# Three taps of a depthwise convolution as products on VectorE, added to TensorE's 28 taps

## What was changed

TensorE computes the first 28 taps (seven steps `q`). VectorE computes the last three taps and the bias for all four tiles into a new tile `late` (which lies where `sq`, `ysq` and part of `accx` lie): twelve products of 318 columns in each layer, nine ahead of the first softmax maximum and three behind it. `save_conv` moves from ScalarE to VectorE, as the sum of PSUM and `late`. The tap weights come through two more small loads and one more transpose in the first FFN.

```diff
-                def save_conv(ct):                      # on ScalarE
-                    act.wait_ge(conv_done, 4 * m + ct + 1)
-                    for src, dst, n in ((0, 0, SEQ), (SAMPLE_AT, SEQ, DEC)):
-                        last = act.activation(y[:, ct * T + dst:ct * T + dst + n], bank(5 + 2 * (ct % 2), lo=src, n=n),
-                                              ACT.Identity, bias=par[:, cvec(0, m, ct):cvec(0, m, ct) + 1])
-                    last.then_inc(yc_saved, 1)
...
+                def tap_product(ct, n):                 # on VectorE
+                    shifted = ext[:, ct, TAPS - 1 - n:TAPS - 1 - n + CO]
+                    w = par[:, last_tap(2 - n, m, ct):last_tap(2 - n, m, ct) + 1]
+                    if n == 0:
+                        ins_ = dve.tensor_scalar(late[:, ct, :], shifted, w, par[:, cvec(0, m, ct):cvec(0, m, ct) + 1],
+                                                 ALU.mult, ALU.add)
+                    else:
+                        dve.wait_ge(dve_chain, taps_at[ct])
+                        ins_ = dve.scalar_tensor_tensor(out=late[:, ct, :], in0=shifted, scalar=w, in1=late[:, ct, :],
+                                                        op0=ALU.mult, op1=ALU.add)
+                    ins_.then_inc(dve_chain, 1)
+                    n_chain[0] += 1
+                    taps_at[ct] = n_chain[0]
+
+                def save_conv(ct):
+                    dve.wait_ge(conv_done, 4 * m + ct + 1)
+                    dve.wait_ge(dve_chain, taps_at[ct])
+                    for src, dst, n in ((0, 0, SEQ), (SAMPLE_AT, SEQ, DEC)):
+                        last = dve.tensor_tensor(y[:, ct * T + dst:ct * T + dst + n], bank(5 + 2 * (ct % 2), lo=src, n=n),
+                                                 late[:, ct, src:src + n], ALU.add)
+                    last.then_inc(yc_saved, 1)
+
+                for n in range(3):
+                    for ct in range(3):
+                        tap_product(ct, n)
                 softmax_max(0)
+                for n in range(3):
+                    tap_product(3, n)
                 softmax_max(1)
...
                 softmax_norm(3)
+                save_conv(0)
                 softmax_max(4)
                 softmax_max(5)
                 softmax_norm(4)
+                save_conv(1)
...
                 softmax_norm(7)
+                save_conv(2)
                 save_odd(5)
                 softmax_max(8)
                 softmax_max(9)
                 softmax_norm(8)
                 softmax_norm(9)
+                save_conv(3)
...
-                    for q in range(TQ // 2 * half, TQ // 2 * (half + 1)):
+                    for q in range(4 * half, (4, TQ - 1)[half]):
                         for g in range(4):
                             last = pe.matmul(bank(b, slice(QUAD * g, QUAD * (g + 1)), n=CO),
                                              wconv[:, ct % 2, g * TQ + q, :],
-                                             rep[ct // 2][:, g, ct % 2, 4 * q:4 * q + CO], start=(q == 0), stop=(q == TQ - 1))
+                                             rep[ct // 2][:, g, ct % 2, 4 * q:4 * q + CO], start=(q == 0), stop=(q == TQ - 2))
```

More of the change, by code:

```diff
@@ L88, in cvec, with last_tap @@
     return 6 * DEPTH * KD + (n * DEPTH + l) * CT + ct
+def last_tap(j, l, ct):
+    return 120 + (l * 3 + j) * CT + ct
 def build(nc, ins, consts, outs):
@@ L118, in build @@
         cinv = sb("cinv", [P, T])
+        accx_at = at[0]
         accx = sb("accx", [P, T])
@@ L121, in build @@
         ysq = sb("ysq", [P, 2 * T])
+        acc_at = at[0]
+        late_taps_at = acc_at - CT * CO * 4
+        assert late_taps_at >= accx_at and late_taps_at % 32 == 0
         acc = sb("acc", [P, T])
@@ L140, in build @@
         sinT = sb("sinT", [P, T])
-        par = sb("par", [P, 120])
+        par = sb("par", [P, 120 + 3 * DEPTH * CT])
         tap4 = sb("tap4", [P, DEPTH * GROUPS * TQ])
@@ L202, in build @@
         prow = sb("prow", [120, P])
+        lastrow = sb("lastrow", [3 * DEPTH * CT, P])
         assert at[0] <= proj_at + V * T * 4
@@ L207, in build @@
         assert at[0] <= proj_at + 24 * T * 4
+        at[0] = late_taps_at
+        late = sb("late", [P, CT, CO])
+        assert at[0] <= acc_at
         at[0] = shared_a
@@ L409, in _ @@
                                      ins[name].rearrange("l (c p) -> (l c) p", p=P)).then_inc(par_in, 16)
+                    for l in range(DEPTH):
+                        r = 3 * CT * l
+                        sp.dma_start(lastrow[r:r + 3 * CT, :],
+                                     ins["conv_w"][l, TAPS - 3:TAPS, :].rearrange("j (c p) -> (j c) p", p=P)).then_inc(par_in, 16)
                 else:
@@ L550, in ffn @@
                     act.wait_ge(par_T, 2)
-                    act.activation(par[:], bank(4, n=120), ACT.Copy).then_inc(par_ready, 1)
+                    act.activation(par[:], bank(4, n=120 + 3 * DEPTH * CT), ACT.Copy).then_inc(par_ready, 1)
                     act.wait_ge(taps_T, 1)
@@ L778, in mixer @@
                 save_pT(0)
-                save_conv(0)
                 save_pT(1)
                 softmax_exp(4)
-                save_conv(1)
                 softmax_exp(5)
@@ L785, in mixer @@
                 softmax_exp(6)
-                save_conv(2)
                 softmax_exp(7)
@@ L791, in mixer @@
                 sqrt_table()
-                save_conv(3)
                 save_att_sample()
@@ L1221, in save_odd @@
                     dve.tensor_copy(pairT[:, n % 4, :], bank(1, n=384)).then_inc(oddT_ready, 1)
+                taps_at = {}
+                def tap_product(ct, n):
[21 more added lines that the diff above has]
+                        tap_product(ct, n)
                 softmax_max(0)
+                for n in range(3):
+                    tap_product(3, n)
                 softmax_max(1)
@@ L1583, in ffn @@
                 if f == 0:
-                    pe.wait_ge(par_in, 16 * 9)
-                    pe.transpose(bank(4, n=120), prow[:], ident[0:120, 0:120]).then_inc(par_T, 1)
+                    pe.wait_ge(par_in, 16 * (9 + DEPTH))
+                    pe.transpose(bank(4, n=120), prow[:], ident[0:120, 0:120])
+                    pe.transpose(bank(4, lo=120, n=3 * DEPTH * CT), lastrow[:],
+                                 ident[0:3 * DEPTH * CT, 0:3 * DEPTH * CT]).then_inc(par_T, 1)
                     pe.wait_ge(taps_in, 16 * TQ * DEPTH)
```

## What the kernel has to compute

```python
u = a * jax.nn.sigmoid(g)
ext = jnp.concatenate([hist, u], axis=1)          # 30 rows of history ahead of u
y = lax.conv_general_dilated(ext, conv_w[:, None, :], window_strides=(1,), padding='VALID',
        dimension_numbers=('NWC', 'WIO', 'NWC'), feature_group_count=C_CONV) + conv_b   # 31 taps, depthwise
y = jax.nn.silu(layer_norm(y, ln_g, ln_b))
```

## Baseline

| | |
|---|---|
| time, median of 3 runs | 1227.45 us |
| the profiled execution's own time | 1226.5 us |
| its span | 1224.7 us |
| granted TensorE clock, mean | 0.999 |
| TensorE matmul busy | 1212.2 us (99%) |
| VectorE busy | 799.1 us (65%) |
| ScalarE busy | 629.2 us (51%) |
| GpSimd busy | 144.4 us (12%) |
| chain that ended last, TensorE's share | 93% |
| convolution matmuls (line 1730) in 326 to 362 us, first layer | 256 records, 18.6 us summed |
| ScalarE's convolution saves (line 721), same stretch | 8 in 2.6 us |
| VectorE's two scalings of one softmax block (line 1207), at 354.84 us | 0.55 us |

### Its profile

One profiled execution on the slowest core, in us unless ns is written; L12 is line 12 of the kernel. 1 busy time (PEld: TensorE's weight loads), 2 busy tenths in 40 slices (PEclk: granted clock), 3 DMA queues, 4 the chain that ended last, 5 costly groups with the idle time before them and its releaser, 6 DMA issues.

```text
span 1224.7 us, 24595 instructions
## 1 busy us (share of the span) xinstructions
PE 1212.2 (99%) x9497; PEld 1157.7 (95%) x9497; DVE 799.1 (65%) x1470; ACT 629.2 (51%) x1057; POOL 144.4 (12%) x85
## 2 busy tenths in 40 slices
PE   9999999999999999999999999999999999999997
PEld 8999999979869999999999999998896799999997
DVE  6766654779566866654487665448985677666543
ACT  5544444545856644444454444435475765444442
POOL 3000010066610000000000000003564000000000
PEclk9999999999999999999999999999999999999999
DMA  7554555535904355544535455455376044545451
GB/s 218 182 171 164 168 169 163 179 110 153 243 31 134 107 196 171 170 154 164 165 104 198 151 167 182 157 169 182 99 199 181 2 162 157 186 163 167 150 171 41
DMA packets 189270, 189.84 MB, mean 155 GB/s; under 512 B 9530, under 2 KB 185130, under 8 KB 189198
## 3 DMA queue, kind: packets, MB, share of 16 engines
q1 hardware_dynamic: 188366, 188.26, 48.3%
q0 software_dynamic: 672, 0.51, 0.2%
q10 hardware_dynamic: 160, 0.07, 0.0%
HBM read 179.21 MB, written 3.93 MB: 150 GB/s over the span
## 4 chain that ended last, share of the span: by engine, by line
PE 93%; DVE 3%; issue 1%; ACT 1%; DMA 1%; ACTq 0%; DVEq 0%
PE ps L1395 26%; PE ps L1397 26%; PE ps L1396 26%; PE ps L1730 3%; PE ps L1474 1%; PE ps L1475 1%; PE ps L1478 1%; DMA raw<-in_ffn_w_up 1%; DVE upd L942 1%; PE ps L1406 1%; PE ps L1772 1%; DVE x L950 1%; ACT whi L487 1%; PE ps L1794 0%; DVE wlo L883 0%
## 5 line engine op out<-in xcount | busy, mean ns | idle before, releaser
L883 DVE TENSOR_TENSOR wlo<-raw,whi 128x1024 fp32r<-128x1024 f32 (+1 forms) x285 | 341.7, 1200 | 287.5 <-ACT whi L487 282.8
L1395 PE MATMUL ps<-hh,wlo 128*128 128x288 f32 x1768 | 525.9, 297 | 2.1 <-DVE wdiag L1136 1.1
L1396 PE MATMUL ps<-hl,whi 128*128 128x288 f32 x1768 | 521.6, 295 | 0.0
L1397 PE MATMUL ps<-hh,whi 128*128 128x288 f32 x1768 | 519.9, 294 | 0.0
L487 ACT ACTIVATE whi<-raw 128x1024 fp32r<-128x1024 f32 (+1 forms) x329 | 339.8, 1035 | 244.4 <-PE ps L1397 228.4
L1395 PEld LDWEIGHTS ps<-hh,wlo 128*128 128x128 f32 x1768 | 331.3, 187 | 5.7 <-DVE wlo L883 1.9
L1397 PEld LDWEIGHTS ps<-hh,whi 128*128 128x128 f32 x1768 | 332.9, 188 | 0.0
L1396 PEld LDWEIGHTS ps<-hl,whi 128*128 128x128 f32 x1768 | 331.9, 188 | 0.3
L1395 PE MATMUL ps<-ghi,wlo 128*128 128x288 f32 x704 | 208.5, 296 | 0.0
L1396 PE MATMUL ps<-glo,whi 128*128 128x288 f32 x704 | 207.7, 295 | 0.0
L1397 PE MATMUL ps<-ghi,whi 128*128 128x288 f32 x704 | 207.0, 294 | 0.0
(11 more groups left out here) (230 smaller groups left out, 1085.6 us busy)
## 6 DMA issues: line engine op xcount, KB each, us to landing
raw<-in_ffn_w_up SPq DMA_DIRECT2D x86, 1024.0 KB, 5.1
raw<-in_ffn_w_down SPq DMA_DIRECT2D x32, 1024.0 KB, 5.0
raw<-in_w_in SPq DMA_DIRECT2D x24, 1024.0 KB, 5.3
raw<-in_ffn_w_down SPq DMA_DIRECT2D x16, 768.0 KB, 4.2
raw<-in_w_out SPq DMA_DIRECT2D x8, 1024.0 KB, 5.9
rep<-ext SPq DMA_DIRECT2D x64, 86.5 KB, 3.9
raw<-in_ffn_w_up SPq DMA_DIRECT2D x4, 512.0 KB, 6.7
kc<-in_cache_k SPq DMA_DIRECT2D x2, 1024.0 KB, 8.2
```

The source lines that it names most:

```text
L883: dve.tensor_tensor(wlo[:, split_slot, 0:n, :], raw[:, raw_slot, 0:n, cols], whi[:, split_slot, 0:n, :].bitcast(F32), ALU.subtract).then_i ...
L1395: pe.matmul(out, wlo[:, slot, k, :], hi, start=start, stop=False)
L1396: pe.matmul(out, whi[:, slot, k, :], lo, start=False, stop=False)
L1397: return pe.matmul(out, whi[:, slot, k, :], hi, start=False, stop=stop)
```

## Measured

Run time went up by 1.0%.

The changed kernel takes 1239.52 us, the median of 4 runs (1238.29 to 1242.57), against 1227.40 us for the kernel before, the median of 4 runs here (1227.16 to 1228.05): a ratio of 1.0101, with a 95% interval of 1.0089 to 1.0113. It is 12.1 us slower. The execution that was profiled is the slowest of the four: 1242.57 us, span 1240.8 us.

The account below looks back on a forecast made before the run. The prediction took TensorE to bound the kernel where the change acts: 4.4 us won, less 0.4 (two layers' lag) and 0.3 (transpose, waits), gives 3.7 us and 1223.8 us, range 1222.3 to 1226.4 us.

Parts of the forecast that it names:

- their price on the path is near zero: VectorE ahead of the first softmax maxima: 5.1 us of products a layer fit into waits of 4.84 and 3.40 us.
- The size of the products: On VectorE, per layer: 0.43 us for a product of 318 columns, 5.1 us for twelve.
- the mask copy takes part of the first wait: VectorE's 4.84 us wait: part may be needed for the mask copy; the later slack should take what spills over.
- The strongest way to slower: Two VectorE stalls, 1.66 us each, in each layer's last saves and sums: 6.6 us, 1229.7 us; slower by over 0.2%: 0.07.
- The gain of 4.4 us: TensorE's convolution tiles, one step of eight removed: 0.55 us a tile, 2.2 us a layer, 4.4 us in all.
- both layers' lag: VectorE's chain into the convolution's mean comes about 2 us earlier instead of 2.2; 0.4 us for two layers.
- The 0.3 us put down for the extra transpose and its waits: First FFN's extra transpose, 0.2 us at most, plus slight growth of TensorE's 0.92 us wait: 0.3 us for transpose and waits.

## Afterwards

### Why the prediction was wrong

The forecast was 1223.8 us, faster; the kernel took 1239.52 us and is slower by 12.1 us.

**The main cause.** The twelve products of a layer put VectorE into the time in which GpSimd splits weights (it writes the low parts `wlo` of the streamed weights), and VectorE's instructions with all their tensors in SBUF were held there until a split ended. A product of 318 columns that takes 0.54 us alone took 2.68 and 2.66 us beside splits of 2.81 and 2.62 us, and the nine products ahead of the first softmax maximum took 8.1 us. The number that shows it: with GpSimd's last four splits of each layer cut to one column, and every product where the change put it, the kernel took 1224.54 us, 15.0 us less. The kernel before with the same four splits cut took 1227.39 us, no different from the 1227.84 us of the uncut kernel beside it. With all products kept but moved to where GpSimd is quiet, it took 1227.31 us. The Trainium skill, "SBUF — State Buffer", section "Who interferes with whom", says that VectorE and GpSimd share one pair of SBUF ports, which one instruction holds to its end, and that a VectorE instruction contends for it when it has two SBUF inputs (against a GpSimd instruction that reads SBUF) or runs in a two-port mode. The traces here agree: the products read `ext` and `late`, both in SBUF, and lasted 2.7 us beside splits that read `raw` and `whi`; a softmax maximum whose scores come from PSUM took its usual 0.72 us in the kernel before while GpSimd ran splits. Scalings with one SBUF input were held too; whether they ran in a two-port mode no run shows.

**The step that failed: "their price on the path is near zero".** It was argued from two idle times of VectorE ahead of the first two maxima, 4.84 and 3.40 us, that 5.1 us of products fit in. The size of the products was right: 0.43 us each was forecast, and with the splits cut nine of them took 3.84 us from the first start to the next instruction (single rows last 0.44 to 0.55 us and overlap). Their place was not. The idle time was read on VectorE alone, without the row of GpSimd for the same microseconds, in which the kernel before shows three splits back to back:

```profile
321.89 7.10 POOL L1342 TENSOR_TENSOR wlo<-raw,whi 128x1024 fp32r<-128x1024 f32 x3 [3.43 <-ACT whi L487]
```

ScalarE's mask copy, which releases VectorE, ended at 320.7 us; so 1.2 us of the 4.84 us were free of both. That the mask copy takes part of the first wait was foreseen, and it alone was harmless: with the splits cut the first maximum was 1.5 us late and the second and third on time.

**Why 4 us of stall in VectorE became 6 to 8 us in a layer.** The delay grew on the way. The first maximum came 5.7 us late. ScalarE stood idle 5.52 us for it, because it does the exponential of that block before it takes the next projections out of PSUM and before its next weight splits, and TensorE waited 1.38 and 1.43 us for those projections. The late splits on ScalarE made GpSimd's next two late as well, and these now fell on VectorE's two scalings (2.39 and 2.40 us instead of 0.75 and 0.50), behind which TensorE waited another 2.85 us. Behind the gaps TensorE's granted clock fell. TensorE's rows of the changed kernel in the second layer:

```profile
942.16 2.42 PE L1889 MATMUL ps<-ident,proj 128*128 128x128 f32 x12 [1.43 <-ACT proj L636]
...
950.16 1.09 PE L1831 MATMUL ps<-ident,prob 128*128 128x128 f32 x4 [2.85 <-DVE vrow L1266]
...
951.39 4.47 PE L1771 MATMUL ps<-rep,wconv 128*32 128x318 f32 x32
```

The view by stretches of the changed kernel (columns: length, busy time of TensorE, its weight loads, VectorE, ScalarE and GpSimd, granted clock, DMA share, GB/s):

```profile
336.00:338.00 2.00, 2.00 (x15) 1.19 (x14) 1.96 (x3) 0.00 (x0) 2.00 (x1) 0.50 0.07 24
...
952.00:954.00 2.00, 2.00 (x20) 0.71 (x16) 1.03 (x5) 0.24 (x2) 0.00 (x0) 0.50 0.83 289
```

A granted clock of 0.50 is the lower of the two levels, 1.2 and 2.4 GHz. In both layers it fell behind the two waits of 1.4 us (0.50 from 336 to 338 and from 944 to 946 us). In the second layer it came back (0.99 from 946 to 948 us) and fell again in the wait of 2.85 us; in the first layer that wait left it at 1.00 (342 to 344 us). Twelve transposes that began at 334.86 us took 2.68 us instead of 1.53, and in the second layer a half of a convolution tile took 4.47 us instead of 2.35. With the splits cut, the same stretches had a granted clock of 1.00. No run separated the clock's part from the waits' part, but the rows allow an estimate. TensorE's rows at the lower clock, each against the same row at full clock, are 1.6 us longer in the first layer and 4.5 us in the second. With the new waits (6.5 and 5.7 us) and without the 2.2 us of matmuls that went, that makes 5.9 and 8.0 us, where the two layers' stretches became 6.2 and 8.0 us longer. So about 6 of the 14 us are the lower clock.

**The strongest way to slower was the right mechanism in the wrong place, with too small a chance.** The forecast named stalls of VectorE like a pair of scalings that took 2.21 us where 0.55 is usual, priced them at 6.6 us in the last saves and sums, which gave 1229.7 us, and gave slower 7 in 100. That pair overlaps a GpSimd instruction in the trace before (GpSimd's build of convolution weights runs from 349.51 to 351.43 us, the pair from 349.38 to 351.59). Had the cause of that row been looked up, the products would have been priced by it. In the named place it cost little: ahead of the last two saves two pairs were held in the first layer (1.86 and 1.74 us) and none in the second, and TensorE waited 0.86 us. The saves, which read PSUM and one SBUF tile, took 0.51 or 0.52 us for both parts of a tile in the first layer and were not the cost: without the products, and with the saves on VectorE, the kernel took 1225.54 us.

**The gain of 4.4 us was there on TensorE, and half of it reached the end.** A convolution tile became 0.53 us shorter, as forecast (0.55). With the products left out altogether the kernel was only 2.3 us faster than before, where the forecast had 3.7 us with the products in. TensorE came early to two things that VectorE makes: the value rows (0.6 us in each layer) and the first layer's channel sum (0.9 us). These 2.1 us are the missing half. The forecast had put 0.4 us for both layers' lag, from VectorE's own work; what set the lag were two more VectorE rows held beside GpSimd, a scaling of two columns that took 1.64 instead of 0.17 us and a pair that took 1.74 instead of 0.55. With GpSimd's last four splits cut, the wait for the value rows was gone, and the changed kernel with all its products was 2.9 us faster than the kernel before with the same cut (1224.54 against 1227.39 us). The 0.3 us put down for the extra transpose and its waits was of the right size: from TensorE's first weight matmul to the first layer's last rope sum the four profiles with the extra transpose take 306.8 to 307.3 us, against 306.6 and 306.7 us without it.

### What to carry to other kernels

Before work is put into an engine's idle time, read the rows of every engine that shares something with it over the same microseconds: idle time on VectorE while GpSimd runs was not free here for instructions whose tensors are all in SBUF. A row that takes three or four times its usual duration is a measurement of such sharing; find what ran beside it and price the new work by it. And when TensorE bounds the kernel, a stage made shorter on it is worth only what the other engines' results allow: take it out alone, as here, to see the most that can be won.

### What the runs showed of the hardware that was not expected

- Each held product waited for one split, and the next product for the next: with two GpSimd splits back to back, one product got through at each boundary (2.68 and 2.66 us). GpSimd's splits became longer as well (2.81 and 2.62 us, against 2.37 on average where three of them took 7.10 us). The first of the two is on record from 323.32 us, while a product that had begun at 322.99 was under way; that product and the one from 323.34 us took their usual 0.44 and 0.54 us. That the split waited for them fits its 0.44 us more; no run separates it.
- A VectorE instruction on a few columns can be held too: in the kernel with the products moved, a scaling of 128 rows by 2 columns (line 1221, 331.84 us) took 1.64 us where 0.17 is usual. It began 0.75 us after a GpSimd split had started and ended with it. The kernel before has the same row (331.39 us, 1.64 us, beside the split from 330.64), where it cost TensorE no wait.
